# Twelve gate tiles of an input projection as six pairs of seven products each, with sums and low halves made on VectorE

**Profiler page.** One profiled execution on the slowest core, in us unless ns is written; L12 is line 12 of the kernel. 1 busy time (PEld: TensorE's weight loads), 2 busy tenths in 40 slices (PEclk: granted clock), 3 DMA queues, 4 the chain that ended last, 5 costly groups with the idle time before them and its releaser, 6 DMA issues.

```text
span 1479.5 us, 30423 instructions
## 1 busy us (share of the span) xinstructions
PE 1465.2 (99%) x11774; PEld 1161.5 (79%) x11774; DVE 866.9 (59%) x1635; ACT 960.1 (65%) x1310; POOL 585.3 (40%) x582
## 2 busy tenths in 40 slices
PE   9999999999999999999999999999999999999997
PEld 9955677887777877777777777877777777888886
DVE  4244677763232000108888888777325678888978
ACT  5797765676565555667777776777966677563330
POOL 5344443342333343465555555676533334100000
PEclk9999999999999999999999999999999999999999
DMA  7334342332323655736666633333358977162313
GB/s 273 86 86 119 92 122 64 94 109 82 103 82 104 175 150 138 231 88 175 174 181 177 181 87 86 86 97 102 113 160 260 298 232 241 56 227 76 115 58 128
DMA packets 300560, 203.66 MB, mean 138 GB/s; under 512 B 11153, under 2 KB 285041, under 8 KB 299583
## 3 DMA queue, kind: packets, MB, share of 16 engines
q1 hardware_dynamic: 295271, 191.37, 45.0%
q10 hardware_dynamic: 5160, 10.48, 1.9%
HBM read 185.67 MB, written 16.87 MB: 137 GB/s over the span
## 4 chain that ended last, share of the span: by engine, by line
PE 87%; DVE 8%; ACT 4%; issue 1%; DVEq 0%; POOL 0%; ACTq 0%
PE ps L2116 62%; PE ps L2494 7%; PE ps L2517 7%; PE ps L2188 3%; DVE tok L1899 1%; PE ps L2254 1%; PE ps L2383 1%; PE ps L2527 1%; PE ps L2373 1%; DVE sums_tmp L1912 1%; DVE sample_tmp L1911 1%; DVE half_op L1899 1%; DVE both_gates L1954 1%; ACT x L1130 1%; PE ps L2342 1%
## 5 line engine op out<-in xcount | busy, mean ns | idle before, releaser
L2116 PE MATMUL ps<-x,whi 128*128 128x288 f16 (+2 forms) x4864 | 925.4, 290 | 0.0
L2116 PE MATMUL ps<-x,wlo 128*128 128x288 f16 (+2 forms) x2432 | 706.4, 290 | 0.0
L2116 PEld LDWEIGHTS ps<-x,whi 128*128 128x128 f16 x4864 | 471.5, 98 | 148.2 <-issue 8.4
L942 POOL TENSOR_TENSOR wlo<-scaled,whi 128x1024 f16<-128x1024 f32 x192 | 414.6, 2181 | 351.6 <-ACT whi L1075 351.6
L2116 PEld LDWEIGHTS ps<-x,wlo 128*128 128x128 f16 x2432 | 237.9, 98 | 71.2
L1060 ACT ACTIVATE few<-ps 128x1 f32<-128x1 f32 x80 | 13.6, 170 | 280.5 <-PE ps L2127 270.1
L1074 ACT ACTIVATE scaled<-raw,few 128x1024 f32<-128x1024 f32 x160 | 183.2, 1145 | 16.1 <-ACT tmp_gate L1224 7.2
L2494 PE MATMUL ps<-b,whi 128*128 128x288 f16 x1024 | 188.2, 286 | 0.0
L1075 ACT ACTIVATE whi<-raw,few 128x1024 f16<-128x1024 f32 x160 | 182.3, 1139 | 0.0
L1813 DVE SCALAR_TENSOR_TENSOR ps<-U,dwT,ps 128x512 f32<-128x512 f32 x232 | 175.2, 755 | 0.0
L1053 ACT ACTIVATE squares<-raw 128x2048 bf16<-128x2048 f32 x79 | 150.1, 1900 | 0.0
(11 more groups left out here) (337 smaller groups left out, 1690.4 us busy)
## 6 DMA issues: line engine op xcount, KB each, us to landing
raw<-in_w_in_dram SPq DMA_DIRECT2D x82, 1024.0 KB, 5.5
wo_raw<-in_w_o_dram SPq DMA_DIRECT2D x28, 1024.0 KB, 11.6
both_gates<-gates_dram SPq DMA_DIRECT2D x16, 576.0 KB, 6.9
early_w<-in_w_att_out_dram SPq DMA_DIRECT2D x16, 512.0 KB, 4.3
early_w<-in_w_conv_out_dram SPq DMA_DIRECT2D x16, 512.0 KB, 5.5
raw<-in_w_att_out_dram SPq DMA_DIRECT2D x16, 512.0 KB, 4.7
raw<-in_w_conv_out_dram SPq DMA_DIRECT2D x16, 512.0 KB, 6.0
gates_dram<-tmp_gate ACTq DMA_DIRECT2D x24, 288.0 KB, 2.1
```

The lines of the kernel that those rows point to most:

```text
L942: ins = nc.gpsimd.tensor_tensor(wlo16[:, buf, c], scaled[:, c], whi16[:, buf, c], ALU.subtract)
L2116: ins = mm(ps[:, bank + half, 0:width], w[b][:, k, :], x16[:, k, x, t0 + half * width:t0 + (half + 1) * width], start=(k == 0 and m == 0), ...
```

**Starting point.**

- time, median of 3 (lowest to highest): 1480.98 us (1480.75 to 1481.05)
- profiled execution: time, span: 1481.28 us, 1479.5 us
- PE busy: 1465.2 us (99%)
- DVE / ACT / POOL busy: 866.9 (59%) / 960.1 (65%) / 585.3 (40%) us
- chain that ended last: PE 87%, DVE 8%, ACT 4%, issue 1%
- granted TensorE clock: 0.998

**Computes.**

```python
q, k, v, iq, ik, iw, za, cu, zc, gt = jnp.split(x @ w_in, cuts, axis=-1)   # x (592, 2048)
...
gt = gt.reshape(*lead, N_BRANCH, D_MODEL)                                  # 2 x 2048 columns
...
gate = jax.nn.sigmoid(gt.astype(jnp.float32)).astype(x.dtype)
mixed = gate[..., 0, :] * a_br + gate[..., 1, :] * c_br
return layer_norm(DEEPNORM_ALPHA * x + mixed @ w_o, ln_post_g, ln_post_b)
```

**Modification.** The tiles 12 to 23 of the first half's gates are taken two at a time. Such a pair is a 2x2 block matrix (two blocks of 1024 rows, two tiles of 128 columns), and the 576 output tokens are cut in two halves of 288. Seven products of one weight block or sum of blocks with one token half or sum of token halves give the four result blocks, in place of eight. One product is 8 slices x 3 matmuls of 288 columns: 168 matmuls a pair for 192.

DVE gets new work. Once, between the attention groups 1 to 4, `combos` makes four sums of token blocks for 8 slices, with their high and low parts. For each pair it makes four sums of weight blocks (128x1024), seven low parts (128x1024), and eight additions into the results, besides a common scale. ACT makes seven high parts (128x1024) a pair, two sums of squares, one copy out of PSUM and the two tanh; the scaled copy falls away. POOL has nothing to do for these tiles. The operands rotate through four slots, each with one PSUM bank; the raw tiles lie in two pairs of buffers. The attention's steps on DVE and ACT are put between these operations at fixed places. The tile after the stretch, N_ZA, and the one after it get their norms by another path.

```diff
+GP, GATE_FROM = 6, N_GT + 12
+GATE_TILES, GATE_OPS, GATE_SUMS, GATE_STEPS = 2 * GP, 7 * GP, 4 * GP, 7 * GP
+GATE_ORDER = ("A11", "A22", "S2", "S1", "S3", "A12", "S4")
+GATE_HOME = dict(A11=(0, 0), A22=(1, 1), S2=(0, 0), S1=(1, 1), S3=(1, 0), A12=(0, 1), S4=(0, 1))
+GATE_SUM_AT = dict(S1=1, S3=2, S2=3, S4=4)
+GATE_FREED = (0, 2, 1, 3, 5, 6, 7)
+C_T1, C_T3, C_T2, C_T4 = range(4)
...
+
+def gate_slot(o):
+
+    return o % 4 if o < GATE_OPS - 2 else o - GATE_OPS + 4
+
+
+def gate_before(o):
+
+    return o - 4 if o < GATE_OPS - 2 else o - 2
...
+            def load_gates(p):
+
+                sp.wait_ge(op_lo, 7 * (p - 2) + 5)
+                load_gate(p, 1)
+                sp.wait_ge(op_lo, 7 * (p - 2) + 7)
+                load_gate(p, 0)
 
...
             for n in range(N_Q + 3, N_GT):
                 split_scaled(n, DH ** -0.5)
-            for n in range(N_GT, N_ZA + 1):
+            for n in range(N_GT, GATE_FROM):
                 split_scaled(n, 0.5)
+            pool.wait_ge(lo_ready, GATE_FROM)
+            pool.wait_ge(scale_step, scale_at(GATE_FROM, 0))
+            pool.sem_inc(lo_ready, GATE_TILES)
+            pool.sem_inc(scale_step, 4 * GATE_TILES)
...
+            def gate_high(o):
+
+                p, name = o // 7, GATE_ORDER[o % 7]
+                if name in GATE_SUM_AT:
+                    act.wait_ge(op_sum, 4 * p + GATE_SUM_AT[name])
+                if name == "A11":
+                    act.wait_ge(weight_scale_ready, p + 1)
+                if o < 4:
+                    act.wait_ge(block_used, GATE_FROM - 1 + o // 2)
+                else:
+                    act.wait_ge(op_used, gate_before(o) + 1)
+                nc.scalar.activation(gate_ops[gate_slot(o)][:, 0:SPLIT], gate_half(p, name), ACT.Copy,
+                                     scale=gate_scale[:, p % 2:p % 2 + 1]).then_inc(op_hi, 1)
+
+            def gate_square(p, b, nth):
+                square_small(gate_tile(p, b), gate_raw[p % 2][b][:, :], squares_at(gate_tile(p, 0)) - 2 + 2 * nth,
+                             *gate_here_of(p, b))
+
+            def gate_p1(p):
+
+                act.wait_ge(op_used, 7 * p + 1)
+                act.wait_ge(gate_stored[0], 16 * (GROUPS + p))
+                nc.scalar.activation(tmp_gate[:, 0, 0:OUTH], ps[:, gate_slot(7 * p), 0:OUTH], ACT.Copy
+                                     ).then_inc(p1_copied, 1)
+
+            def gate_out(p, b):
+
+                act.wait_ge(out_step, 7 * p + (5 if b else 7))
+                nc.scalar.activation(tmp_gate[:, b, :], tmp_gate[:, b, :], ACT.Tanh, scale=gate_back[:, p % 2:p % 2 + 1]
+                                     ).then_inc(tile_taken, 1)
+                act.wait_ge(tile_taken, GATE_FROM - C_OF + 2 * p + (3 if b else 4))
+                act.dma_start(gates[gate_tile(p, b) - N_GT], tmp_gate[:, b, :]).then_inc(gate_stored[b], 16)
+
...
+            for o in range(2, GATE_OPS - 2):
+                p, at_op = divmod(o, 7)
+                s = GROUPS + p
+                gate_high(o)
+                if p < GP - 1 and at_op in (3, 4):
+                    gate_square(p + 1, 4 - at_op, at_op - 3)
+                if at_op == 4:
+                    before_pair(s)
+                    if p == GP - 1:
+                        gate_p1(p)
+                if at_op == 5:
+                    gate_p1(p)
+                if p and at_op == 1:
+                    exps(s - 1)
+                    if s - 1 == S_LAST:
+                        load_biases(0)
+                    if s - 1 == S_NEW[1]:
+                        load_biases(1)
+                if p and at_op in (2, 3):
+                    gate_out(p - 1, 3 - at_op)
+                if o == GATE_OPS - 5:
+                    square_small(N_ZA, raw[:, N_ZA % 2, :], squares_at(N_ZA) - 2, raw_here[N_ZA % 2], LANDED[N_ZA])
+            act.wait_ge(hi_ready, GATE_FROM)
+            act.sem_inc(hi_ready, GATE_TILES)
+            act.sem_inc(half_hi, GATE_TILES)
+            za_high(0)
+            gate_high(GATE_OPS - 2)
...
+            za_high(1)
+            square_small(N_ZA + 1, raw[:, (N_ZA + 1) % 2, :], squares_at(N_ZA + 1) - 2,
+                         raw_here[(N_ZA + 1) % 2], LANDED[N_ZA + 1])
+            gate_out(GP - 1, 1)
+            gate_out(GP - 1, 0)
             before_pair(PAIRS)
             next_hi(N_ZA)
...
+            def combos(k):
+
+                own, down = x16[:, k, :, META:TOK], x16[:, WK + k, :, META:TOK]
+                first = [own[:, x, :].rearrange("p (c t) -> p c t", c=2) for x in range(2)]
+                second = [x16[:, k:k + WK + 1:WK, x, META + OUTH:TOK] for x in range(2)]
+                t, t1, t3 = comb_tmp[:, :, :], comb_tmp[:, 0, :], comb_tmp[:, 1, :]
+                link(nc.vector.tensor_tensor(t, second[0], first[0], ALU.subtract))
+                link(nc.vector.tensor_tensor(t, t, second[1], ALU.add))
+                link(nc.vector.tensor_tensor(t, t, first[1], ALU.subtract))
+                high, low = [comb[:, k, C_T1:C_T3 + 1, x, :] for x in range(2)]
+                link(nc.vector.tensor_copy(high, t))
+                link(nc.vector.tensor_tensor(low, t, high, ALU.subtract))
+                for kind, out, before, c in ((C_T2, t3, t1, slice(OUTH, OUTW)), (C_T4, t1, t3, slice(0, OUTH))):
+                    link(nc.vector.tensor_tensor(out, down[:, 0, c], before, ALU.subtract))
+                    link(nc.vector.tensor_tensor(out, out, down[:, 1, c], ALU.add))
+                    high, low = [comb[:, k, kind, x, :] for x in range(2)]
+                    link(nc.vector.tensor_copy(high, out))
+                    link(nc.vector.tensor_tensor(low, out, high, ALU.subtract))
+                dve.sem_inc(combos_ready, 1)
+
+            taken = [0]
+
+            def gate_low(o):
+
+                p, name = o // 7, GATE_ORDER[o % 7]
+                op = gate_ops[gate_slot(o)]
+                dve.wait_ge(op_hi, o + 1)
+                nc.vector.scalar_tensor_tensor(op[:, SPLIT:], gate_half(p, name), gate_scale[:, p % 2:p % 2 + 1],
+                                               op[:, 0:SPLIT], ALU.mult, ALU.subtract).then_inc(op_lo, 1)
+
+            def gate_sum(p, name):
+
+                first, second, op = dict(S1=("A21", "A22", ALU.add), S3=("A11", "A21", ALU.subtract),
+                                         S2=("S1", "A11", ALU.subtract), S4=("A12", "S2", ALU.subtract))[name]
+                dve.wait_ge(op_lo, 7 * p + (6 if name == "S4" else 2))
+                if name != "S1":
+                    dve.wait_ge(op_sum, 4 * p + GATE_SUM_AT[name] - 1)
+                a, b = [gate_half(p, "S3" if x == "A21" else x) for x in (first, second)]
+                nc.vector.tensor_tensor(gate_half(p, name), a, b, op).then_inc(op_sum, 1)
+
+            def gate_scaled(p, norm):
+
+                if p >= 2:
+                    dve.wait_ge(tile_taken, GATE_FROM - C_OF + 2 * (p - 2) + 4)
+                scale, back = gate_scale[:, p % 2:p % 2 + 1], gate_back[:, p % 2:p % 2 + 1]
+                branch_scale(norm, scale, back)
+                link(nc.vector.tensor_scalar(back, back, 0.5, x_back, ALU.mult, ALU.mult))
+                dve.sem_inc(weight_scale_ready, 1)
+
+            def gate_add(out, o, before):
+                taken[0] += 1
+                nc.vector.tensor_tensor(out, ps[:, gate_slot(o), 0:OUTH], before, ALU.add).then_inc(out_step, 1)
+                dve.wait_ge(out_step, taken[0])
+
+            def gate_evict(o):
+
+                p, at_op = divmod(o, 7)
+                c11, c12 = tmp_gate[:, 0, 0:OUTH], tmp_gate[:, 0, OUTH:]
+                c21, c22 = tmp_gate[:, 1, 0:OUTH], tmp_gate[:, 1, OUTH:]
+                if at_op < 2:
+                    return
+                dve.wait_ge(op_used, o + 1)
+                if at_op == 2:
+                    dve.wait_ge(p1_copied, p + 1)
+                    dve.wait_ge(gate_stored[1], 16 * (GROUPS + p))
+                    if p < GP - 1:
+                        link(nc.vector.tensor_copy(gate_norm, ps[:, gate_slot(o), 511:512]))
+                    gate_add(c12, o, c11)
+                    gate_add(c21, o - 1, c12)
+                    if p < GP - 1:
+                        gate_scaled(p + 1, gate_norm)
+                if at_op == 3:
+                    gate_add(c12, o, c12)
+                if at_op == 4:
+                    gate_add(c22, o, c12)
+                    gate_add(c21, o, c21)
+                if at_op == 5:
+                    gate_add(c11, o, c11)
+                if at_op == 6:
+                    gate_add(c12, o, c12)
...
+                    p_lows(s)
+                    if s <= 4:
+                        combos(2 * s - 2)
+                    if s == GROUPS - 1:
+                        dve.wait_ge(norm_here, GATE_FROM - N_IQ + 1)
+                        slot = norm_slot(GATE_FROM)
+                        gate_scaled(0, w_norm[:, slot:slot + 1])
+                    outputs_copied(s)
                 i = groups[s][0]
...
```

(234 more changed lines are left out.)

112 lines of the change are left out of this document (70 added, 42 removed).

**Effect.** New time over old: 1.008, so slower.

| | before | after |
|---|---|---|
| time, median (lowest to highest) | 1481.01 us (1480.75 to 1481.16) | 1492.76 us (1491.74 to 1493.79) |
| ratio, 95% interval | | 1.008 (1.0062 to 1.0097) |
| span of the profiled execution | 1479.5 us | 1490.1 us |
| PE busy / matmuls | 1465.2 us / 11774 | 1456.1 us / 11630 |
| DVE busy | 866.9 us (59%) | 1038.0 us (70%) |

The 144 matmuls are gone and PE is busy for less time, but it now waits. The windows of after that answer to the earlier trace rows: in the first PE has idle time and a lower granted clock (0.97), in the second it is busy all the time, as before.

What follows compares the result with a forecast made beforehand. PE was taken to bound the kernel: 17.5 us saved, less 4 us given back (token sums 1, entry and pairs 1, exit 2), makes -13.5 us. Forecast 1467.5 us, between 1462.5 and 1476, with chance 0.82 for faster.

Steps and rivals of the forecast that it cites:

- The saving: Six pairs of gate tiles: 144 fewer matmuls at 0.12 us each take 17.5 us off PE's path to the end.
- The price of DVE's operations: Per pair: seven low parts at 1.28 us, four sums at 1.22, eight additions at about 0.45, together 17.5 us; scale about 1 us.
- the share: In the pairs DVE is near 90% busy against 20 us of matmuls a pair, but does not set the pace.
- the allowance for operand supply: At the entry and within the pairs: 1 us given back by PE waiting for operands.
- The output projection W_o: Same scheme with four slots; its matmuls lost only 1.0 us to DVE's low parts in 1008.
- The token sums: Perhaps 6 us a slice, in gaps of 6.7 and 12 us where DVE waits for PE; 1 us allowed for holding up PE.
- The exit: Behind the pairs: 2 us given back, as N_ZA's high and low parts and the next tile's norm come late.
- The strongest other way: DVE blocks on attention results between low parts; PE waits some 4 us a pair, 24 in all: about 1487 us; slower: 0.10.

**Why the prediction was wrong.**

It forecast 1467.5 us and faster; the kernel took 1492.76 us for 1481.01 us before. The main cause: two side inputs that PE needs among the products come too late, now that the products take less time. One is the sum of the squares of the next pair's weights, from which its scale is made; ACT squares, PE adds up. The other is the pages of cached keys for the sample tokens' attention scores (logits), which SyncE loads in four sets into one buffer. In the pairs PE stood 11.7 us for the squares and 4.8 us for the keys, and its clock was lower behind most of these waits. With the squares moved ahead in ACT's order alone the kernel took 1486.3 us, with only the first set of keys loaded 1486.44 us, with both 1476.83 us, below the time of before. Without three sets of keys the kernel is no replacement and only shows what the waits cost. Of the kernels that load all keys none was faster than before.

- **The saving held.** Seven products for eight spare 24 matmuls in each of six pairs; the forecast put "144 x 0.12 = 17.5 us" on PE's path. A product of 24 matmuls takes 2.94 us in the trace, so the 144 are worth 17.6 us.
- **The price of DVE's operations held, the share did not.** Low parts, sums and additions took 1.28, 1.22 and 0.45 us as forecast. Over the six pairs (459 to 627 us) DVE was busy for 114.1 us, 19 us a pair with the attention's steps, for 18.5 us forecast without them. But a pair lasted 28 us and not 20, so DVE's share was 68% and not "near 90%"; the rest of the time it waited for ACT and PE in turn.

Windows of the changed kernel, the six pairs and then the same with the two tiles behind them (length, then PE, PEld, DVE, ACT, POOL busy, clock, DMA); in the longer one PE is idle for 17.6 us:

```profile
459.00:627.00 168.00, 150.92 (x1248) 114.76 (x1247) 114.06 (x175) 92.42 (x119) 5.42 (x6) 0.95 0.49 137
459.00:643.00 184.00, 166.37 (x1432) 126.77 (x1431) 114.93 (x178) 101.85 (x133) 10.93 (x14) 0.95 0.52 149
```

- **The step that failed** is the allowance for operand supply, "1 us at the entry and within the pairs". It asked whether DVE's work fits into the time of a pair, and not whether each input, of whichever engine, is there when PE comes to it. By PE's timeline the losses are:

| loss | us |
|---|---|
| four waits for the next pair's squares | 11.7 |
| products behind these waits, over 2.94 us each (4.59, 4.71, 5.60, 3.03) | 6.2 |
| wait for the last key pages, and the lower clock behind it (1.93 for 1.04, 3.62 for 2.94) | 4.8 + 1.6 |
| later begin of the first product (458.93 for 456.16 us) | 2.8 |
| one wait for a low part | 0.6 |
| sum, less 17.6 spared | 10.1 (the span grew by 10.6) |

- **The squares** were not in the sum. Each pair needs its own scale, so a second chain runs beside that of the operands: tile landed, ACT's two squares, PE's sum, DVE's scale, ACT's high part. ACT takes its work in order. It waited up to 6.4 us for DVE's in-place weight sums ahead of the third product's high part, and the squares, which could have run in that gap, stood behind two more high parts; moved ahead, they left PE no wait for squares. A later place for the sum in PE's order was not tried. The output projection W_o, which runs the same scheme, was taken as proof that four operand slots suffice. For the low parts that was right (0.6 us of waiting in 42 products), but in W_o one scale is made ahead of all products, so its small loss (1.0 us in 1008 matmuls) could not show this chain.
- **The keys** were not in the sum either. The last set can be asked for only when the logits before have used the buffer, at 587.9 us; its 16 loads take 17.4 us to issue and the last lands at 607.8 us. Before, the four steps of logits lay 25 to 29 us apart. Now the last lies five products, 15 us, behind the third. With these logits put one product later the kernel took 1489.34 us, 3.4 us less, and the wait for keys fell to 2.7 us. It also fits that early squares alone give back only 6.5 us: PE then came sooner and waited 11.5 us for keys.
- **The token sums** (sums of token blocks, DVE's work), made between the attention groups ahead of the pairs, were put at 6 us in gaps of 6.7 and 12 us, of which "a little" would hold up PE. The first took 9.2 us (311.4 to 320.65), since one operation met POOL's work (below), and PE waited 2.2 us for the copy behind it.
- **The exit** was put at 2 us for the parts of the tile behind the pairs. They were in time; PE waited 0.6 us there, for the last low part.
- **The strongest other way** that the forecast named was near in time by luck: 1487 us by 24 us of waiting, with DVE blocked by attention results. PE waited for DVE's low parts 0.6 us as changed, 3.8 us with the squares early, and 5.7 us with only the first set of keys loaded besides. DVE is thus the third limit behind the other two, and it has a part in the first: ACT's gaps ahead of the squares were waits for DVE's weight sums.
- **What was left** with both waits out of the way: 1476.83 us is still above the forecast range, which ended at 1476. The first product began 3.5 us later than its place before (459.67 for 456.16 us), and PE waited 5.7 us for DVE's low parts and 2.3 us for keys. The first two alone exceed the 2 us forecast for DVE's token sums and for the entry and the pairs. Whether all of the 17.6 us could be had was not tried.

**What to carry to other kernels.**

Where a change shortens the work of the busiest engine, list every input that it waits for, with the place of its producer in that engine's order and the time from the event that releases it; a busy share below one does not show that it comes in time. Inputs whose cadence is fixed by a reused buffer (here 20 us from "buffer free" to "landed") must be counted against the new, shorter interval. Of several late inputs the first hides the others: taking away one gave 6.5 us, the other 6.3 us, both 15.9 us.

**What the runs showed of the hardware.**

**A wait of PE can cost more than its length.** PE stood still for 4.54 us up to 578.45 us, waiting for the sum of squares. In the window of this wait the granted clock was 0.85 and in the next 0.81, and the product behind the wait took 5.60 us (578.56 to 584.16) for 2.94 us. Windows of the changed kernel (columns as above):

```profile
570.00:580.00 10.00, 5.46 (x41) 3.87 (x40) 3.61 (x4) 8.76 (x14) 0.00 (x0) 0.85 0.31 99
580.00:590.00 10.00, 10.00 (x132) 6.46 (x131) 7.60 (x14) 3.29 (x4) 0.00 (x0) 0.81 0.21 59
```

The product thus ran in part at the lower of the two levels, 1.2 GHz for 2.4 GHz. Not every wait did this: behind the one of 1.88 us the next product took 3.03 us. The Trainium skill (TensorE: Matmul & The Clock Gate, Part 1) says that the clock of the array is gated to half by how busy it has been. The trace agrees: a granted clock of 0.81 behind the wait of 4.54 us, and 1.00 where PE had no wait (660 to 720 us).

**DVE and POOL held each other up.** One subtraction of the token sums took 0.75 us as a rule and 2.72 us where POOL was in its own subtraction (308.58 to 313.51 us). DVE's and POOL's timelines of the changed kernel:

```profile
311.41 2.72 DVE L1872 TENSOR_TENSOR comb_tmp<-x 128x576 f32<-128x576 f16 x1
...
331.86 0.75 DVE L1872 TENSOR_TENSOR comb_tmp<-x 128x576 f32<-128x576 f16 x1
...
341.68 2.44 DVE L1872 TENSOR_TENSOR comb_tmp<-x 128x576 f32<-128x576 f16 x1
```

```profile
308.58 4.93 POOL L1010 TENSOR_TENSOR wlo<-scaled,whi 128x1024 f16<-128x1024 f32 x2 [3.53 <-ACT whi L1157]
...
341.37 4.75 POOL L1010 TENSOR_TENSOR wlo<-scaled,whi 128x1024 f16<-128x1024 f32 x2 [4.50 <-ACT whi L1157]
```

The Trainium skill (SBUF — State Buffer, Who interferes with whom) says that a VectorE instruction with two inputs in SBUF contends with a GpSimd instruction that reads SBUF, for a pair of ports that one holds for its whole instruction while the other stands still. The trace agrees: DVE's subtraction ended 0.6 us after POOL's second one (314.13 and 313.51 us), and its 2 us more are about one of POOL's two (2.2 us each on average). POOL lost less: its two took 4.93 and 4.75 us in the rows above and 4.23 us at 432.93 us, where DVE had no work.

**The key pages were bound by their issue.** The 16 small loads of the last set (64 KB each) took 17.4 us to issue on SyncE, about 1.1 us apart, while a load landed 1.9 us (median) after its issue. SyncE's timeline of the changed kernel:

```profile
588.87 17.43 SPq L804 DMA_DIRECT2D kTs<-in_cache_k_dram  x16
```
